# Block 1's mixers: the streamed weight blocks placed behind the turn, P.V and rows of a step

**Trace summary.** The page is one execution under the profiler, slowest core; times in us unless marked ns, Lnnn a source line. Parts: engine busy times, 40 slices in busy tenths (PEclk is TensorE's granted clock), DMA queues, the critical chain, the costliest instruction groups (busy, mean ns, idle before and its releaser), DMA issues.

```text
span 2556.1 us, 33016 instructions
## 1 busy us (share of the span) xinstructions
PE 2519.2 (99%) x11986; PEld 2058.2 (81%) x11986; DVE 1317.2 (52%) x1556; ACT 566.7 (22%) x1033; POOL 1519.6 (59%) x858
## 2 busy tenths in 40 slices
PE   8999999999999999999999999999999988999998
PEld 6888888778888888888888778888887776888887
DVE  5555527656555315556137656555227656655512
ACT  2110014652111001110015552101013564111000
POOL 5666666436666666666665536666664322666664
PEclk9999999999999999999999999999999999999999
DMA  4232222113223323222322112232333111322332
GB/s 168 95 98 99 94 96 75 58 42 99 93 97 98 98 93 97 98 94 95 99 94 72 53 50 96 98 118 94 99 99 132 54 39 34 99 98 92 98 99 74
DMA packets 66148, 228.67 MB, mean 89 GB/s; under 512 B 8720, under 2 KB 11664, under 8 KB 65680
## 3 DMA queue, kind: packets, MB, share of 16 engines
q1 hardware_dynamic: 64352, 225.67, 27.0%
q10 hardware_dynamic: 1712, 1.82, 0.2%
HBM read 225.36 MB, written 2.10 MB: 89 GB/s over the span
## 4 chain that ended last, share of the span: by engine, by line
PE 96%; DVE 1%; ACT 1%; POOL 1%; issue 1%; DMA 0%; SPq 0%; DVEq 0%; POOLq 0%; ACTq 0%
PE bank L606 28%; PE bank L608 28%; PE bank L607 28%; PE bank L623 2%; PE bank L755 2%; PE bank L740 2%; PE bank L724 1%; PE bank L629 1%; PE bank L725 1%; PE bank L978 1%; PE bank L993 1%; DMA raw<-in_stream 0%; POOL wl L570 0%; PE bank L614 0%; PE bank L970 0%
## 5 line engine op out<-in xcount | busy, mean ns | idle before, releaser
L570 POOL TENSOR_TENSOR wl<-raw,wh 128x1024 fp32r<-128x1024 f32 x412 | 1035.8, 2514 | 34.4
L567 POOL TENSOR_SCALAR wh<-raw 128x1024 fp32r<-128x1024 f32 x412 | 445.9, 1082 | 983.6 <-PE bank L608 946.4
L606 PE MATMUL bank<-xh,wh 128*128 128x512 f32 x2096 | 818.8, 391 | 0.2 <-POOL wl L570 0.2
L607 PE MATMUL bank<-xl,wh 128*128 128x512 f32 x2096 | 816.4, 390 | 0.0
L608 PE MATMUL bank<-xh,wl 128*128 128x512 f32 x2096 | 816.2, 389 | 0.0
L608 PEld LDWEIGHTS bank<-xh,wl 128*128 128x128 f32 x2096 | 393.4, 188 | 83.0
L606 PEld LDWEIGHTS bank<-xh,wh 128*128 128x128 f32 x2096 | 393.5, 188 | 81.4 <-POOL wl L570 0.6
L607 PEld LDWEIGHTS bank<-xl,wh 128*128 128x128 f32 x2096 | 393.5, 188 | 81.2 <-issue 0.2
L606 PE MATMUL bank<-acth,wh 128*128 128x512 f32 (+1 forms) x902 | 346.5, 384 | 0.0
L607 PE MATMUL bank<-actl,wh 128*128 128x512 f32 (+1 forms) x902 | 346.2, 384 | 0.0
L608 PE MATMUL bank<-acth,wl 128*128 128x512 f32 (+1 forms) x902 | 346.2, 384 | 0.0
(11 more groups left out here) (269 smaller groups left out, 2346.4 us busy)
## 6 DMA issues: line engine op xcount, KB each, us to landing
raw<-in_stream SPq DMA_DIRECT2D x412, 512.0 KB, 3.7
x<-in_x SPq DMA_DIRECT2D x4, 512.0 KB, 7.6
w1k<-in_w1k SPq DMA_DIRECT2D x1, 2048.0 KB, 9.0
w1v_low<-in_w1v SPq DMA_DIRECT2D x1, 1024.0 KB, 6.9
w1v_high<-in_w1v SPq DMA_DIRECT2D x1, 1024.0 KB, 10.1
out_dram<-x SPq DMA_DIRECT2D x4, 256.0 KB, 2.4
out_dram<-x SPq DMA_DIRECT2D x1, 768.0 KB, 3.7
invcount<-in_c_invcount ACTq DMA_DIRECT2D x1, 512.0 KB, 5.7
```

What stands on the lines that cost most here:

```text
L567: nc.gpsimd.tensor_scalar(wh[:, h, :, :], src, 1.0, 1.0, ALU.mult, ALU.mult)\
L570: nc.gpsimd.tensor_tensor(wl[:, h, :, :], src, wh[:, h, :, :].bitcast(F32), ALU.subtract).then_inc(split_done, 1)
L606: mm = nc.tensor.matmul(bank, wh[:, slot, k, :], rh, start=start, stop=False)
L607: mm = nc.tensor.matmul(bank, wh[:, slot, k, :], rl, start=False, stop=False)
```

**Old kernel.**

| what | before |
|---|---|
| time, median of 3 (lowest to highest) | 2559.09 us (2556.93 to 2560.37) |
| the profiled execution: its own time | 2558.25 us |
| the profiled execution: its span | 2556.1 us |
| TensorE (PE) busy | 2519.2 us (99%) |
| VectorE (DVE) busy | 1317.2 us (52%) |
| ScalarE (ACT) busy | 566.7 us (22%) |
| GpSimd (POOL) busy | 1519.6 us (59%) |
| chain that ended last | PE 96% |

**Task.**

```python
h = rmsnorm(x, mix_norm[l])
proj = h @ w_in[l]                    # 256 columns for the pool, then q, k, v of 12 heads of 64
q = apply_partial_rope(q, cos, sin)
k = apply_partial_rope(k, cos, sin)
y_attn = dilated_mixture_attention(q, k, v)   # three dilated windows, one mixture per head
x = x + concatenate([y_pool, y_attn]) @ w_out[l]
```

**Patch.** In steps 1, 3, 4, 5, 6 and 7 with `g > 2`, the `fill` of the step is issued at the end of the step instead of directly behind the scores. The fills of steps 0 and 2 and those of `g = 1` stay where they were. In the last pair there is no work left to fill, and nothing changes.

```diff
                         if (s == 0 or g == 1) and work:
                             fill(j, work, FILL[s])
                         scores(g)
-                        if s > 0 and g != 1 and work:
+                        behind = g > 2 and s not in (0, 2)
+                        if s > 0 and g != 1 and work and not behind:
                             fill(j, work, FILL[s])
                         if j == PAIRS - 1 and s in OUT_EARLY:
                             out_blocks(0, OUT_EARLY[s], s == 0)
                         if s == 1:
                             value_turn(j)
                         if g == 2:
                             pe.wait_ge(proj_read, l * U_PROJ + 5)
                         if g >= 2:
                             turn(g - 2)
                         if s == 2 and j > 0:
                             values(2 * j - 1)
                         if s == 3 and j > 0:
                             reciprocal_rows(j - 1)
                         if s == 6:
                             values(2 * j)
+                        if work and behind:
+                            fill(j, work, FILL[s])
                         if j == PAIRS - 1 and s in (1, 4):
                             pooled_map(s // 4)
```

**Predicted.** The prediction took TensorE to bound the kernel where the change acts. It added 7.2 us of standstill at the value turns to 2559.1 us, giving 2566.3 us; it predicted 2566 us, range 2561.5 to 2572.

**Effect.** New time over old: 1.0024, so close to no change.

| what | before | after |
|---|---|---|
| time, median of 10 | 2558.57 us | 2564.89 us |
| the profiled execution: its own time, span | 2558.25 us, 2556.1 us | 2564.83 us, 2562.7 us |
| TensorE busy | 2519.2 us | 2519.6 us |
| VectorE busy | 1317.2 us | 1310.8 us |

The kernel became slower by 6.3 us: a ratio of 1.0024, with a 95% interval of 1.0016 to 1.0032. TensorE does the same work in the same busy time; what was added is time in which it stands still.

The account below looks back on a forecast made before the run.

Parts of the forecast that it names:

- TensorE has no waits in the mixer: Mid-mixer, TensorE is busy 20.00 of 20 us; a reorder gains only by ending its waits, and none is worth counting.
- The borders between long and short matmuls: Places where a short transpose stands ahead of a matmul, leaving a weight load uncovered: their number was to stay the same.
- Only the value turn loses its cover: Step 1's value turn could start at 459.31, but VectorE's scaled v comes at 460.10; most other operations keep enough cover.
- The size: TensorE stands still about 0.9 us at the value turn, in 4 pairs of 2 layers: 8 x 0.9 = 7.2 us.
- The way out: TensorE's queue catches up at value turns; about 0.4 us per pair lost, 3 us in all, 2562 us; within 0.2%: 0.26.

**Why the prediction was right.**

The main cause of the outcome is one wait: at step 1 of four pairs in each of two layers, TensorE comes to the value turn (the transposes of the pair's v, line 733) before VectorE has scaled v. The change took away the four blocks of fill (matmuls with the next pair's weights) that ran in between. The trace after shows the wait eight times, 5.4 us of idle TensorE in all, where the trace before has none, and the two mixers are 6.90 us longer. With the fill of step 1 put back and the other moves kept the kernel took 2558.19 us, with that fill alone moved 2566.04 us, against 2558.86 us before.

Point by point:

- **TensorE has no waits in the mixer, so a reorder can gain nothing there.** This held. From the first to the last value turn of each mixer the kernel before has no wait of TensorE in its list. With the fills of steps 3 to 7 moved and that of step 1 left in place, the time was 0.9997 of before (0.9988 to 1.0006). ScalarE gets the turn of step 1 earlier (2.69 us behind the scores of step 0 instead of 4.55 us), but no wait of TensorE ended sooner by it.
- **The borders between long and short matmuls stay as many.** This held too, as far as the time of the same run shows it: the place where a long matmul follows short transposes, with a weight load that is not covered, only moves from the scores to the fill. Behind a turn the first matmul of the fill now takes 0.32 us to the next start (461.95 to 462.27), where the first of the scores took 0.32 us before (462.85 to 463.17); behind a long matmul it is 0.23 us.
- **Only the value turn loses its cover.** This held. It is the only new line in TensorE's waits, and moving it behind the turn and the fill, with every fill left where the change put it, gave 2559.01 us.
- **The size: 0.9 us per pair, 8 times, 7.2 us.** The mechanism and the count were exact; the size was slightly high. The time by which v comes after TensorE was taken as 0.79 us, and the trace after has the same (v at 461.06, the value turn possible from 460.27). The rest, about 0.11 us for the signal and an uncovered weight load, was an estimate; the value turn started 0.05 us behind v's end. So from start to start the wait cost 0.84 us, and a pair became 0.86 us longer, 6.9 us in all. The spans of the two profiled executions lie 6.6 us apart: the part behind the mixers was 0.4 us shorter after the change (1059.96 against 1060.36 us). The medians lie 6.3 us apart, which fits within the spread of single runs (2563.48 to 2565.96 us after).
- **The way out: TensorE's queue catches up part of the wait, because the turn behind the value turn is ready, and some 3 us are lost instead of 7.2.** It did not, for a reason the runs show: the turn was ready, since with the two exchanged it started 0.23 us behind the scores, but in the changed kernel it stood behind the value turn and started only at 461.60. The Trainium skill states in "TensorE: Matmul & The Clock Gate", section "The mechanism", that matmuls are strictly first in, first out, with no reordering; the trace agrees, with the ready turn held for the whole 0.67 us of idle time. Exchanging them in the program got back half of the mixers' loss (3.4 us left of 6.9).

**What to carry to other kernels.**

Work that waits for nothing is cover, and when it is moved the question is which consumer it stood ahead of: for each one, take the producer's end and the consumer's new earliest start from the trace, and their difference is the price per repetition, but for a small rest (here 0.79 us by the trace before, 0.86 us measured). Where the engine that sets the time has no waits to end, and as many uncovered weight loads in the new order as in the old, there is nothing to win: here, moving the fills of steps 3 to 7 left the time at 0.9997 of before. Where two instructions stand behind each other and one is ready earlier, the ready one goes first: here the turn issued ahead of the value turn halved the mixers' loss, from 6.9 to 3.4 us.

**What the runs showed of the hardware that was not expected.**

A signal from VectorE to TensorE is quick: v ends at 461.06 and the weight load of the value turn starts at 461.10, 0.04 us later; with the turn put first, 460.41 and 460.46. A standstill costs more than its idle time in the records: 0.67 us of idle were 0.84 us from start to start, since records of matmuls that follow each other overlap.

And the time behind the mixers differs by some microseconds between kernels that are the same there: 2557.8 - 1499.07 = 1058.7 us with the turn put first, 2564.9 - 1502.60 = 1062.3 us with the fill of step 1 alone moved. The traces show where: in the second block, from 590 to 690 us behind the last value turn. Up to 580 us behind it the matmuls of all six kernels start at the same distance within 0.1 us; at the end of that stretch the kernel with the turn put first is 1.4 us ahead of the kernel before and the one with the fill of step 1 alone moved 2.0 us behind it, and over the next 340 us these distances stay. In this stretch TensorE's granted clock falls to the lower of its two levels, 1.2 of 2.4 GHz. Its mean over the 100 us is 0.95 with the turn put first, 0.93 before and 0.91 with the fill of step 1 alone moved. Ahead of the fall, from 590 to 600 us, TensorE was busy for 6.5 to 6.6 of the 10 us in every kernel. So the longer time goes with the lower mean clock, though not exactly: the full change has 0.95 as well and is ahead by 0.4 us only. Why the clock stays low for longer in one execution than in another is not shown. An effect of 2 us on this kernel is better read from the stretch it acts in than from the whole.
